# Scores of the second mixer on 64-row and 32-row tiles instead of 96 rows, in a two-block transformer kernel

## The diff under test

The shared key is projected with its 32 columns repeated four times, so that it fills all 128 rows of its bank, and it is rotated there on 128 rows. The plain features of queries and keys are copied as they lie, two heads in 128 rows, four copies of 128 rows each instead of eight of 64. The rotated query features stay in q_rope, four heads to 128 rows, with one addition a bank instead of four. The spreading copies and their semaphore go. The scores of a turn are two matmuls on 64-row tiles (plain features), and then, added to the same banks, two on 32-row tiles: rows 0 to 31 and 32 to 63 for even pairs of heads, 64 to 95 and 96 to 127 for odd ones. The projection of the key uses the common helper `project`, with halves of four feature tiles instead of five and three. Waits count the fewer copies.

```diff
--- before.py
+++ after.py
         elif kind == "kpe":
-            w = np.zeros((D, B_QK), np.float32)
-            w[:, B_NOPE:] = w_in[:, o3 + Q_LORA + KV_LORA:]
-            put(n, _tile(w))
+            put(n, _tile(np.tile(w_in[:, o3 + Q_LORA + KV_LORA:], (1, P // B_ROPE))))
...
         qk_a = place(64, 8, S)
-        q_b = place(64, 8, S)
+        q_nope = place(64, 4, S)
         v_ab = place(80, ST, A_HEADS * HD)
-        k_b = place(92, 8, S)
+        k_nope = place(92, 4, S)
...
@@ tensor engine, mixer_a @@
-                w = arrived(("kpe", 0))
                 pe.wait_ge(lat_raw, 2)
-                for k in range(KD):
-                    if k == 5:
-                        arrived(("kpe", 0), 1)
-                    mm = passes(psum[1][0:B_QK, :], cols_of(w, k * B_QK, B_QK), moved(k), k == 0, k == KD - 1)
-                    if k == 5:
-                        mm.then_inc(half_done, 1)
-                mm.then_inc(block_done, 1)
+                project(("kpe", 0), psum[1][:], moved)
...
-                        lambda: turn_pairs(("kpe",), perm_b, B_QK))
+                        lambda: turn_pairs(("kpe",), perm_b, P))
@@ tensor engine, mixer_b @@
-                        pe.wait_ge(qb_stored, 2 * j - 2)
+                        pe.wait_ge(qb_stored, j - 1)
...
-                pe.wait_ge(qb_stored, 8)
+                pe.wait_ge(qb_stored, 4)
@@ tensor engine, heads_ab @@
-                    pe.wait_ge(kb_stored, 4)
-                    pe.wait_ge(kpe_spread, B_HEADS // 2)
+                    pe.wait_ge(kb_stored, 2)
                 half = lambda c: slice(HD * c, HD * c + HD)
 
                 def q(u, c):
-                    return qk_a[half(c), u[1], :] if u[0] == "A" else q_b[0:B_QK, 2 * u[1] + c, :]
+                    return (qk_a if u[0] == "A" else q_nope)[half(c), u[1], :]
 
                 def k(u, c):
-                    return qk_a[half(c), 4 + u[1], :] if u[0] == "A" else k_b[0:B_QK, 2 * u[1] + c, :]
+                    return qk_a[half(c), 4 + u[1], :] if u[0] == "A" else k_nope[half(c), u[1], :]
+
+                def rotated(bank, u, c, i):
+                    lo = B_ROPE * (2 * (u[1] % 2) + c)
+                    rows = slice(lo, lo + B_ROPE)
+                    return bank, q_rope[rows, u[1] // 2, i * P:i * P + P], kpe[rows, :]
...
                     values_b(2)
-                    pe.wait_ge(kb_stored, B_HEADS)
+                    pe.wait_ge(kb_stored, B_HEADS // 2)
...
-                heads_in_pairs([u for u in UNITS if u[0] == kind], q, k, v, lambda u: [],
+                heads_in_pairs([u for u in UNITS if u[0] == kind], q, k, v, lambda u: [rotated] if kind == "B" else [],
@@ scalar engine @@
-                for h in range(B_HEADS):
-                    act.wait_ge(block_done, done(("qup", 1 + h // 4)))
-                    bank = psum[2 + h // 2 if h < 4 else 4 + h // 2]
-                    act.activation(q_b[0:B_NOPE, h, :], bank[HD * (h % 2):HD * (h % 2) + HD, :], ACT.Copy,
-                                   scale=B_QK ** -0.5).then_inc(qb_stored, 1)
+                for j in range(B_HEADS // 2):
+                    act.wait_ge(block_done, done(("qup", 1 + j // 2)))
+                    act.activation(q_nope[:, j, :], psum[(2, 3, 6, 7)[j]][:], ACT.Copy, scale=B_QK ** -0.5).then_inc(qb_stored, 1)
                 act.wait_ge(block_done, done(("kvk", 0)))
-                for h in range(B_HEADS):
-                    act.activation(k_b[0:B_NOPE, h, :], psum[h // 2][HD * (h % 2):HD * (h % 2) + HD, :],
-                                   ACT.Copy).then_inc(kb_stored, 1)
+                for j in range(B_HEADS // 2):
+                    act.activation(k_nope[:, j, :], psum[j][:], ACT.Copy).then_inc(kb_stored, 1)
@@ vector engine @@
                 for r in range(2):
-
-                    outs = [(q_b[B_NOPE:B_QK, 4 * r + c, :], slice(B_ROPE * c, B_ROPE * c + B_ROPE)) for c in range(4)]
-                    rope_second(("qB", r), q_rope[:, r, :], sin_b, outs)
+                    rope_second(("qB", r), q_rope[:, r, :], sin_b)
...
-                for j in range(B_HEADS // 2):
-                    def spread(j=j):
-
-                        dve.wait_ge(roped, ROPE_AT[("kpe",)] + 1)
-                        dve.tensor_copy(k_b[B_NOPE:B_QK, 2 * j:2 * j + 2, :], kpe[B_NOPE:B_QK, :].unsqueeze(1).broadcast_to(
-                            [B_ROPE, 2, S])).then_inc(kpe_spread, 1)
-                    steps.append(spread)
                 return steps
```

More of the change, by code:

```diff
@@ L614, in build @@
         p_loaded, ple_sig, ple_term, x_ple = sem("p_loaded"), sem("ple_sig"), sem("ple_term"), sem("x_ple")
-        kpe_spread = sem("kpe_spread")
         first_values = sem("first_values")
@@ L1723, in mixer_a @@
                 act.wait_ge(block_done, done(("kpe", 0)))
-                raw_upper(("kpe",), psum[1][0:B_QK, :])
+                raw_upper(("kpe",), psum[1][:])
                 for t in range(7):
@@ L2223, in mixer_a @@
             def mixer_a():
-                rope_first(("kpe",), psum[1][0:B_QK, :], kpe[0:B_QK, :], cos_b[0:B_QK, :])
+                rope_first(("kpe",), psum[1][:], kpe, cos_b)
                 steps = latent_norms()
@@ L2227, in mixer_a @@
                     if t == 0:
-                        rope_second(("kpe",), kpe[0:B_QK, :], sin_b[0:B_QK, :])
+                        rope_second(("kpe",), kpe, sin_b)
                     else:
```

## The computation

```python
def mixer_ab(x, cos_a, sin_a, cos_b, sin_b, w_in, q_norm, w_q_up, kv_norm, w_kv_up, w_out):
    ...
    cq = rms_norm(h[..., o3:o4], q_norm, RMS_EPS)
    qb = (cq @ w_q_up).reshape(B, S, B_HEADS, B_NOPE + B_ROPE)
    q_pe = apply_rope(qb[..., B_NOPE:], cos_b, sin_b, B_ROPE)
    qb = jnp.concatenate([qb[..., :B_NOPE], q_pe], axis=-1)
    ckv = rms_norm(h[..., o4:o5], kv_norm, RMS_EPS)
    kv = (ckv @ w_kv_up).reshape(B, S, B_HEADS, B_NOPE + B_V)
    k_pe = apply_rope(h[..., o5:].reshape(B, S, 1, B_ROPE), cos_b, sin_b, B_ROPE)
    kb = jnp.concatenate([kv[..., :B_NOPE], jnp.broadcast_to(k_pe, (B, S, B_HEADS, B_ROPE))], axis=-1)
    vb = kv[..., B_NOPE:]
    out_b = dense_attention(qb, kb, vb, (B_NOPE + B_ROPE) ** -0.5).astype(x.dtype)
    return jnp.concatenate([out_a, out_b], axis=-1) @ w_out
```

## Where the time went without the edit

| | us |
|---|---|
| median of 3 runs | 2448.11 |
| lowest and highest run | 2447.11, 2448.93 |
| span of the profiled execution, first to last instruction | 2446.3 |
| TensorE busy in it | 2399.1 |
| GpSimd busy | 1911.8 |
| VectorE busy | 1193.8 |
| ScalarE busy | 708.9 |

### One profiled run, no edit

The page is one execution under the profiler, slowest core; times in us unless marked ns, Lnnn a source line. Parts: engine busy times, 40 slices in busy tenths (PEclk is TensorE's granted clock), DMA queues, the critical chain, the costliest instruction groups (busy, mean ns, idle before and its releaser), DMA issues.

```text
span 2446.3 us, 32695 instructions
## 1 busy us (share of the span) xinstructions
PE 2399.1 (98%) x11298; PEld 1869.9 (76%) x11298; DVE 1193.8 (49%) x1595; ACT 708.9 (29%) x1285; POOL 1911.8 (78%) x1577
## 2 busy tenths in 40 slices
PE   8999999999999999999999999999999999999998
PEld 6755788888878854788888777767888878678887
DVE  6586443332281587533342496656222675553224
ACT  2266242330031176333220233244010242440101
POOL 8712698889889744898888898836999988469996
PEclk9999999999999999999999999999999999999999
DMA  5201122222213200222222232211222222112222
GB/s 180 87 18 35 61 89 101 94 94 100 98 69 112 93 20 16 79 103 96 102 94 96 77 117 101 82 49 64 96 102 95 91 99 95 44 56 100 95 103 86
DMA packets 58573, 207.14 MB, mean 85 GB/s; under 512 B 6512, under 2 KB 8944, under 8 KB 58224
## 3 DMA queue, kind: packets, MB, share of 16 engines
q1 hardware_dynamic: 56896, 199.87, 23.6%
q10 hardware_dynamic: 1584, 5.96, 0.6%
HBM read 203.71 MB, written 2.10 MB: 84 GB/s over the span
## 4 chain that ended last, share of the span: by engine, by line
PE 88%; POOL 5%; DVE 4%; issue 2%; ACT 1%; DMA 1%; POOLq 0%; DVEq 0%; SPq 0%; ACTq 0%
PE bank L772 24%; PE bank L774 24%; PE bank L773 24%; PE bank L828 3%; PE bank L913 2%; PE bank L943 2%; PE bank L884 2%; POOL w_hi L2875 2%; PE bank L880 2%; POOL w_lo L2878 2%; PE bank L964 1%; POOL region L2921 1%; PE bank L984 1%; PE bank L888 1%; DMA ring<-in_weights 1%
## 5 line engine op out<-in xcount | busy, mean ns | idle before, releaser
L2875 POOL TENSOR_TENSOR w_hi<-ring,unit 128x512 fp32r<-128x512 f32 x730 | 824.8, 1130 | 402.1 <-PE bank L774 280.0
L2878 POOL TENSOR_TENSOR w_lo<-ring,w_hi 128x512 fp32r<-128x512 f32 x730 | 994.6, 1363 | 57.2
L772 PE MATMUL bank<-moving_hi,w_hi 128*128 128x512 f32 x1834 | 722.4, 394 | 10.9 <-POOL w_lo L2878 6.8
L774 PE MATMUL bank<-moving_hi,w_lo 128*128 128x512 f32 x1834 | 715.0, 390 | 0.0
L773 PE MATMUL bank<-moving_lo,w_hi 128*128 128x512 f32 x1834 | 714.7, 390 | 0.0
L772 PEld LDWEIGHTS bank<-moving_hi,w_hi 128*128 128x128 f32 x1834 | 344.5, 188 | 98.4 <-issue 15.4
L774 PEld LDWEIGHTS bank<-moving_hi,w_lo 128*128 128x128 f32 x1834 | 344.3, 188 | 72.9
L773 PEld LDWEIGHTS bank<-moving_lo,w_hi 128*128 128x128 f32 x1834 | 344.6, 188 | 71.7 <-issue 1.9
L2820 DVE TENSOR_TENSOR region<-region,bank 128x512 f32<-128x512 f32 x64 | 39.7, 681 | 280.6 <-PE bank L774 280.6
L2030 ACT ACTIVATE region<-bank 128x512 f32<-128x512 f32 x64 | 38.3, 598 | 364.5 <-PE bank L774 364.5
L772 PE MATMUL bank<-hid_hi,w_hi 128*128 (+1 forms) x352 | 137.7, 391 | 0.0
(11 more groups left out here) (397 smaller groups left out, 3789.3 us busy)
## 6 DMA issues: line engine op xcount, KB each, us to landing
ring<-in_weights SPq DMA_DIRECT2D x375, 512.0 KB, 3.2
x<-in_x_t ACTq DMA_DIRECT2D x4, 512.0 KB, 8.4
out<-region SPq DMA_DIRECT2D x8, 256.0 KB, 2.2
region<-in_tables ACTq DMA_DIRECT2D x1, 1312.0 KB, 6.6
region<-in_tables ACTq DMA_DIRECT2D x1, 1024.0 KB, 5.7
region<-in_p_t ACTq DMA_DIRECT2D x2, 512.0 KB, 5.2
region<-in_tables SPq DMA_DIRECT2D x1, 320.0 KB, 10.3
small_w<-in_small_w ACTq DMA_DIRECT2D x1, 320.0 KB, 5.9
```

The lines of the kernel that those rows point to most:

```text
L772: pe.matmul(bank, lhs[0], rhs[0], start=start, stop=False, skip_group_check=True)
L774: return pe.matmul(bank, lhs[1], rhs[0], start=False, stop=stop, skip_group_check=True)
L2875: pool.tensor_tensor(w_parts[0][:, s, at], ring[:, s, at], unit[:, 0:1].broadcast_to([P, BLK // 2]), ALU.mult).then_inc(split_hi, 1)
L2878: pool.tensor_tensor(w_parts[1][:, s, at], ring[:, s, at], w_parts[0][:, s, at].bitcast(F32), ALU.subtract).then_inc(split_ready, 1)
```

## A guess before measuring

TensorE was taken to bound the kernel; early groups +1.50, ten steady turns +3.60, last group +0.21, end of first mixer -0.26 and key projection -0.10 gave +4.95 us on 2448.1, so 2453.1 us, range 2448.7 to 2457.3.

## Measured

Change in run time: +0.19%.

The median is 2453.14 us (2451.84 to 2454.08, 19 runs) against 2448.47 us (2446.70 to 2451.31, 19 runs) for the kernel before on the same chip: 4.67 us more, a ratio of 1.0019 with a 95% interval of 1.0012 to 1.0025. The interval leaves out 1, so the change makes the kernel slower, by 0.19%. The span of the profiled execution is 2451.4 us, 5.1 more than before.

The account below looks back on a forecast made before the run.

Parts of the forecast that it names:

- TensorE bounds both stretches: Projections ahead of the second mixer and ten of its turns: TensorE busy for 21.60 of 21.60 and 38.04 of 38.04 us.
- Part 1: Ahead of the second mixer: 4.8 us less ScalarE and 6.9 us less VectorE work, mostly costed at nothing behind TensorE.
- The end of the first mixer, minus 0.26 us: Last masked maximum starts earlier without a spreading copy on VectorE; the same chain is late next, so 0.26 us saved.
- Part 2: Shared key's projection: 24 matmuls with weights 128 columns wide instead of 96, minus 0.10 us.
- The plain pair at 1.06 us and the rotated pair at 1.06: Second mixer's scores: each pair two passes side by side plus 0.20 us for switching; a turn 4.16 instead of 3.80.
- Ten steady turns: Second mixer's steady stretch: each turn 0.36 us longer, plus 3.60 us together.
- The first five: Second mixer's early groups: 2.26 against 1.72 us each, 2.70 together, less 1.20 of filled waits: plus 1.50 us.
- The last group and what follows it: End of the second mixer: only the time from group start to last pass counts, 1.60 against 1.39: plus 0.21 us.
- A (no switch): Second mixer's scores: 32-row tiles follow 64-row ones without emptying the array; rotated pair 0.86, turns 3.96, 2449.8 us; chance 0.18.
- B (one after another): Second mixer's scores: the 32-row tiles don't run side by side; plus 13.8, 2466.8 us; chance 0.06.
- C (the rotated pair beside the plain one): Second mixer's scores: rotated pair runs in the array's other rows; turns 3.10, faster at 2439.2 us; chance 0.04.
- D (scores hidden): Second mixer's scores are hidden anyway; only 0.36 us of side savings move, 2447.8 us; chance 0.07.

Follow-up runs that it names:

- the copies cut up again: Changed kernel with its eight 128-row copies cut into sixteen of 64 rows and two additions into eight of 32: 2452.74 us, ratio to before 1.0019.
- head by head: Changed kernel with matmuls reordered, plain and rotated of the first head, then of the second: 2547.63 us, ratio to before 1.0399.

## Review

### Why the prediction was right

The time was forecast at 2453.1 us and came out at 2453.14; against the kernel before in the same comparison the difference is +4.67 us where +4.95 was forecast, and +5.1 in the spans of the two profiled executions. That the medians meet within 0.1 us is luck: the kernel before alone moved by 0.36 us between its first 3 runs and the 19 of the comparison, and three terms below were off by 0.1 us each, not all in one direction. That the sum was right in size and in its parts is not luck. The comparison also told more than the prediction allowed it: its interval is 0.07% to either side, 1.6 us, where the prediction put the line to no change at 4.9 us. The steps, as the prediction put them:

- *TensorE bounds both stretches.* Right: the projections stayed at 21.60 us with about half of VectorE's work gone, and with it put back. The ten turns grew by what TensorE's scores grew.
- *Part 1 at nothing.* Right, shown by the copies cut up again.
- *The end of the first mixer, minus 0.26 us.* The right sign, and too large: from its last scores to the projections it is 171.29 - 161.62 = 9.67 us, before 171.68 - 161.86 = 9.82, so 0.15. The maximum did move up, as these lines of VectorE and of ScalarE show:

```profile
162.79 0.69 DVE L2141 CUSTOM_DVE_ANT_0 work<-bank,region 128x512 f32<-128x512 f32 x1 [0.79 <-PE bank L881]
```

```profile
163.81 1.02 ACT L1618 ACTIVATE region<-bank 128x1024 f32<-128x1024 f32 x1 [0.67 <-PE bank L940]
164.73 0.71 ACT L1630 ACTIVATE work<-work,negmax 128x512 f32<-128x512 f32 x1
...
166.14 1.01 ACT L1618 ACTIVATE region<-bank 128x1024 f32<-128x1024 f32 x1
```

  and ScalarE in the kernel before:

```profile
164.97 0.71 ACT L1636 ACTIVATE work<-work,negmax 128x512 f32<-128x512 f32 x1
...
166.51 1.03 ACT L1624 ACTIVATE region<-bank 128x1024 f32<-128x1024 f32 x1
```

  It starts 162.79 - 161.62 = 1.17 us after the scores instead of 1.49, and the transposes come after 3.27 us instead of 3.55. The step that failed is "what is late next there is the same chain". The last turn's exponentials (line 1630) stand behind ScalarE's copy of transposed probabilities (line 1618), which waits for TensorE; they start 3.11 us after the last scores in both kernels (164.73 - 161.62, 164.97 - 161.86). So the earlier maximum gives them nothing. The next copy moves up only as far as these exponentials let it, to 166.14, 4.52 us after the scores instead of 4.65, and the last transposes wait for it, 0.21 us at 167.20. So some 0.15 of the 0.26 came through.
- *Part 2, minus 0.10 us.* The 24 matmuls took 67.68 - 62.24 = 5.44 us instead of 5.56, so 0.12. The first scores of the first mixer are a further 0.12 us earlier than that; 0.11 of it is there at TensorE's first matmul, and is no effect of the change.
- *The plain pair at 1.06 us and the rotated pair at 1.06.* Right to the hundredth, both. The rotated pair was the one term with no row of its own, bounded by 0.86 and 1.72; taking it from the nearest row, the 64-row pair, with its switch, decided the forecast.
- *The groups.* Ten steady turns: +3.49 where +3.60 was forecast. The first five with what lies between them: from the first scores to the group at which the ten turns begin 210.75 - 192.91 = 17.84 us against 209.64 - 193.21 = 16.43, so +1.41. The forecast of +1.50 counted 0.09 for entering the first group too, and that lies ahead of its scores (171.29 to 192.91 is 21.62 us, 171.68 to 193.21 is 21.53); with it +1.50, right to the hundredth. The waits of the earlier trace rows are gone from the timeline, filled by the longer groups. The last group and what follows it: 262.94 - 252.28 = 10.66 against 258.00 - 247.68 = 10.32, so +0.34 where +0.21 was. This is the same step failing again: the prediction's chain behind the last group left out ScalarE's copy, though the bracket in the earlier trace rows names it (L1624). ScalarE in the kernel before and, below, in the kernel after:

```profile
251.49 0.68 ACT L1636 ACTIVATE work<-bank,negmax 128x512 f32<-128x512 f32 x1
```

```profile
256.45 0.68 ACT L1630 ACTIVATE work<-bank,negmax 128x512 f32<-128x512 f32 x1
```

  The last turn's exponentials stand behind the copy of the transposes that follow the whole group, not only its last pass: they start 256.45 - 252.28 = 4.17 us after the group's start instead of 251.49 - 247.68 = 3.81, 0.36 more, while the maximum starts 0.21 later, as forecast (254.58 - 252.28 against 249.77 - 247.68). The sum of the three is 5.33, with the 0.09, against 5.31.

The rivals. A (no switch) fell with the rotated pair at 1.06, and the kernel with tiles of one height showed that its turn was priced rightly: without that switch its turns are 3.95 where the rival had 3.96, and the kernel stands 1.4 us over the one before in its own comparison, within the noise, where the rival had 1.7. B (one after another) fell likewise; head by head, where it does happen, a group takes twice as long. C (the rotated pair beside the plain one) would have given turns of 3.10; only the kernel without the rotated rows has them. D (scores hidden) fell with 13.6 us between that kernel and this one.

### What to carry to other kernels

Count passes and their price, not rows. A head of 96 features cost four passes for two heads, and so did the split: two passes for 64 rows, side by side, and two more for 32 rows on half of the array. Row tiles pay when the tiles that run side by side fill the array; the rotated 32 rows filled half and saved nothing, and the change of tile height within the group added 0.2 us on top. Where one engine was busy in every microsecond of a stretch and never waited, the number of copies beside it on the others was free: 4.1 us on VectorE and 3.1 on ScalarE put back moved nothing. What shortened the scores was another kind of pass: three short ones of 0.23 us for a pair of products in place of two of 0.43. And where a copy is taken out ahead of a wait, look at what stands next in the queue of every engine on the way: here ScalarE's queue let through 0.15 of the 0.26 us that the end of the first mixer was to give.

### What the runs showed of the hardware that was not expected

A TensorE that is busy all the time can lose its clock. Head by head it ran one tile of 64 or of 32 rows at a time, from 192.86 on; from 197 to 200 the granted clock was 0.51, and from 220 to 300 it was 0.56 on average, in stretches at 0.50 and shorter ones at 1.00 with no idle time of TensorE between them. In the projections behind the second mixer it was 1.00. The groups at either level follow the same kinds of work: the transposes and value products stand ahead of the group from 239.29, which takes 8.00 us, and ahead of the one from 251.10, which takes 4.90. With the same matmuls, two tiles side by side, the kernel after kept 1.00 over its 41.53 us, and so did the kernel before with single tiles of 96 rows. The Trainium skill, page "TensorE: Matmul & The Clock Gate", Part 1, says that the gate follows how busy the array has been; the two levels agree with the 8.01 and 4.20 us of a group, but the busy share in the profile, 80.00 of 80.00 us, would not have told that this clock falls. What it is about single narrow tiles that lets it fall, and what brings it back, no run here separates. This order of matmuls, which keeps tiles apart, thus cost 94.5 us against the kernel after, where passes and switches alone, 16 groups of 4.20 instead of 2.12 us, would make an estimated 33 us.
